# The end of a two-block transformer kernel: expert value rows summed by quarters of the width instead of into four partial sums that are folded, and a rearranged norm before the second output product

### Which function is being tuned?

```python
mixed = jnp.concatenate([rmsnorm(o_a, out_norm_swa[l]), rmsnorm(o_b, out_norm_mla[l])], axis=-1)
x = x + g_a[:, None, :] * (mixed @ w_out[l])
h = modulate(rmsnorm(x), sh_f, sc_f)
x = x + g_f[:, None, :] * peer(h, w_peer_query[l], peer_sub_keys[l], peer_expert_u[l], peer_expert_v[l])
return rmsnorm(x, final_norm)
...
# peer, for a block xb of tokens; idx are 16 experts for each of 8 heads
u = expert_u[idx]
act = jax.nn.gelu(jnp.einsum('cd,chkd->chk', xb, u).astype(jnp.float32), approximate=False)
w = (g * act).astype(xb.dtype)
return jnp.einsum('chk,chkd->cd', w, expert_v[idx])
```

### What does the change do?

The v rows of one pick now go to all four column groups, a quarter of the width (256 columns) each, in one bank, so that no partial sums are left to fold. The last eight picks are weighed by 2, 2, 2, 1 and 1, and every group is weighed as soon as allowed instead of two dots later. Residual, gate and the last norm's weight are turned into the same layout (three sets of eight products, and copies) ahead of the picks, and the last norm is taken in that layout, with its square sum in one VectorE instruction. Separately, one idle product (`stay_warm`) is put ahead of the mixed norm's sum product, and that norm's weight is multiplied in before its factor instead of after it.

```diff
-PICK_STEP = 4
+PICK_GROUPS = [(j, 4) for j in range(0, PICKS - 8, 4)] + [(j, 2) for j in range(PICKS - 8, PICKS - 2, 2)] + [(PICKS - 2, 1), (PICKS - 1, 1)]
+GROUP_OF = {j + i: g for g, (j, n) in enumerate(PICK_GROUPS) for i in range(n)}
+PROMPT = PICKS - 8
+QUARTER = D // GROUPS
...
+            act.wait_ge(s["rows_turned"], 1)
+            nc.scalar.activation(own_line[:, 0:2, :], bank[3][:, :].rearrange("p (a n) -> p a n", n=QUARTER), ACT.Copy).then_inc(s["line_set"], 1)
+            act.wait_ge(s["rows_turned"], 2)
+            nc.scalar.activation(own_line[:, 2, :], bank[4][:, 0:QUARTER], ACT.Copy).then_inc(s["line_set"], 1)
+            nc.scalar.activation(same_line[:, :, :], cst2("same_token").unsqueeze(1).broadcast_to([P, GROUPS, OWN]), ACT.Copy).then_inc(s["line_set"], 1)
+            for j, n in PICK_GROUPS:
+                act.wait_ge(s["dots_set"], j + n)
+                nc.scalar.activation(pick_w[:, j:j + n], dots[:, j:j + n], ACT.Gelu).then_inc(s["gelu_set"], 1)
 
             log_exp_tables()
-            act.wait_ge(s["v_used"], PICKS)
-            nc.scalar.activation(acc_sb[:, 0:512], acc_banks[0][:, :], ACT.Copy).then_inc(s["acc_set"], 1)
-            factors(own_features)
+            factors((rstd, bank[0][:, 0:1], 1, D))
...
+            stay_warm(bank[5], 1)
             sum_own(2 * OWN)
             stay_warm(bank[5], 1)
             pe.wait_ge(s["own_normed_set"], 1)
...
+            def turn_to_line(dst, of):
+
+                for c in range(DC):
+                    q, part = divmod(c, 2)
+                    ins = nc.tensor.matmul(dst[q * OWN:(q + 1) * OWN, part * P:(part + 1) * P], of(c), ident[:, :], start=True, stop=True)
+                return ins
+
+            turn_to_line(bank[3][:, 0:QUARTER], lambda c: own_resid[:, c, :])
+            turn_to_line(bank[3][:, QUARTER:2 * QUARTER], lambda c: gate_f[:, c:c + 1].broadcast_to([P, OWN])).then_inc(s["rows_turned"], 1)
+            turn_to_line(bank[4][:, 0:QUARTER], lambda c: vcols("final")[:, c:c + 1].broadcast_to([P, OWN])).then_inc(s["rows_turned"], 1)
...
             for j in range(PICKS):
-                if j % PICK_STEP == 0:
-                    pe.wait_ge(s["weighted_set"], j // PICK_STEP + 1)
+                pe.wait_ge(s["weighted_set"], GROUP_OF[j] + 1)
                 pe.wait_ge(rows_landed[j % ROW_SLOTS], 16 * (j // ROW_SLOTS + 1))
-                rows = slice(j % GROUPS * OWN, (j % GROUPS + 1) * OWN)
-                for half in range(2):
-                    ins = nc.tensor.matmul(acc_banks[half][rows, :], weighted[:, j, :], rows_of(j)[:, D + 512 * half:D + 512 * (half + 1)],
-                                           start=(j < GROUPS), stop=(j >= PICKS - GROUPS))
+                for q in range(GROUPS):
+                    ins = nc.tensor.matmul(expert_sum[q * OWN:(q + 1) * OWN, :], weighted[:, j, :], rows_of(j)[:, D + q * QUARTER:D + (q + 1) * QUARTER],
+                                           start=(j == 0), stop=(j == PICKS - 1))
                 ins.then_inc(s["v_used"], 1)
 
 
-            pe.wait_ge(s["acc_set"], 2)
-            fold(bank[3], acc_sb, range(DC)).then_inc(s["folded"], 1)
-            sum_own(OWN)
+            pe.wait_ge(s["line_set"], 3)
+            pe.wait_ge(s["line_squared"], 1)
+            nc.tensor.matmul(bank[0][:, 0:1], same_line[:, :, :].rearrange("p q n -> p (q n)"), line_sum[:, 0:1],
+                             start=True, stop=True).then_inc(s["norm_summed"], 1)
...
             own_squares(mixed2, 2)
+            step(nc.vector.tensor_tensor(mixed2[:, :, :], mixed2[:, :, :], over_tokens(vcols("out_norm"), DC), ALU.mult))
+            settle()
             dve.wait_ge(s["rstd_set"], 4)
             halves = mixed2[:, :, :].rearrange("p (a c) n -> p a c n", a=2)
-            step(nc.vector.tensor_tensor(halves, halves, rstds[0][:, 0:2 * OWN].rearrange("p (a n) -> p a n", n=OWN).unsqueeze(2).broadcast_to([P, 2, 4, OWN]),
-                                         ALU.mult))
-            settle()
-            nc.vector.tensor_tensor(mixed2[:, :, :], mixed2[:, :, :], over_tokens(vcols("out_norm"), DC), ALU.mult).then_inc(s["own_normed_set"], 1)
+            nc.vector.tensor_tensor(halves, halves, rstds[0][:, 0:2 * OWN].rearrange("p (a n) -> p a n", n=OWN).unsqueeze(2).broadcast_to([P, 2, 4, OWN]),
+                                    ALU.mult).then_inc(s["own_normed_set"], 1)
...
+            def weigh(g):
+                j, n = PICK_GROUPS[g]
+                dve.wait_ge(s["gelu_set"], g + 1)
+                if n == 1:
+                    nc.vector.scalar_tensor_tensor(out=weighted[:, j, :], in0=cst2("same_token"), scalar=pick_w[:, j:j + 1],
+                                                   in1=gate[:, j:j + 1].broadcast_to([P, OWN]), op0=ALU.mult,
+                                                   op1=ALU.mult).then_inc(s["weighted_set"], 1)
+                    return
...
-                if j >= PICK_STEP and j % PICK_STEP == PICK_STEP // 2:
-                    weigh(j - PICK_STEP // 2 - PICK_STEP)
-            weigh(PICKS - PICK_STEP)
-
-
+                done = j + 1 if j >= PROMPT else j
+                while weighed[0] < len(PICK_GROUPS) and sum(PICK_GROUPS[weighed[0]]) <= done:
+                    weigh(weighed[0])
+                    weighed[0] += 1
+
+
+            resid_line, gate_line, final_line = (own_line[:, i, :] for i in range(3))
+            dve.wait_ge(s["line_set"], 2)
             dve.wait_ge(s["v_used"], PICKS)
-            nc.vector.tensor_copy(acc_sb[:, 512:1024], acc_banks[1][:, :]).then_inc(s["acc_set"], 1)
-            dve.wait_ge(s["folded"], 1)
-            add_gated(bank[3], gate_f)
-            dve.wait_ge(s["own_resid_set"], 2)
-            own_squares(own_resid, 1)
+            step(nc.vector.tensor_tensor(gate_line, gate_line, expert_sum, ALU.mult))
+            settle()
+            step(nc.vector.tensor_tensor(resid_line, resid_line, gate_line, ALU.add))
+            settle()
+            nc.vector.tensor_tensor_reduce(gate_line, resid_line, resid_line, 1.0, 0.0, ALU.mult, ALU.add, line_sum[:, 0:1]).then_inc(s["line_squared"], 1)
+            step(nc.vector.tensor_tensor(resid_line, resid_line, final_line, ALU.mult))
+            settle()
             dve.wait_ge(s["rstd_set"], 6)
-            step(nc.vector.tensor_tensor(result[:, :, :], own_resid[:, :, :], over_chunks(rstd[:, 0:OWN], DC), ALU.mult))
-            settle()
-            nc.vector.tensor_tensor(result[:, :, :], result[:, :, :], over_tokens(vcols("final"), DC), ALU.mult).then_inc(s["result_set"], 1)
+            nc.vector.tensor_scalar(result[:, :], resid_line, rstd[:, 0:1], None, ALU.mult).then_inc(s["result_set"], 1)
```

More of the change, by code:

```diff
@@ L414, in build @@
         pick_w = put("pick_w", [P, PICKS])
-        acc_sb = put("acc_sb", [P, D])
+        own_line = put("own_line", [P, 3, QUARTER])
+        same_line = put("same_line", [P, GROUPS, OWN])
+        line_sum = put("line_sum", [P, 1])
         own_add = put("own_add", [P, DC, OWN])
-        result = put("result", [P, DC, OWN])
+        result = put("result", [P, QUARTER])
         assert top[0] <= ffn_end
@@ L436, in build @@
             gate_shift_set gate_exp_set expert_set dots_set gelu_set weighted_set v_used
-            acc_set folded result_set out_stored vector_step scalar_step cond_landed
+            rows_turned line_set line_squared result_set out_stored vector_step scalar_step cond_landed
         """.split()
@@ L467, in vcols @@
             return vec[:, at:at + n]
+        shift_a, scale_a, gate_a, shift_f, scale_f, gate_f = (modv[:, k * DC:(k + 1) * DC] for k in range(6))
         def over_tokens(cols, n):
@@ L524, in build @@
         query_banks = [[bank[6], bank[7]], [bank[1], bank[0]]]
-        acc_banks = [bank[1], bank[2]]
+        expert_sum = bank[2][:, 0:QUARTER]
         def rows_of(j):
@@ L550, in _ @@
             sp.wait_ge(s["result_set"], 1)
-            sp.dma_start(out, result[:, :, :]).then_inc(s["out_stored"], 16)
+            sp.dma_start(out, result[:, :]).then_inc(s["out_stored"], 16)
             sp.wait_ge(s["out_stored"], 16)
@@ L904, in _ @@
             nc.scalar.activation(gate[:, :], gate[:, :], ACT.Exp).then_inc(s["gate_exp_set"], 1)
-            for j in range(0, PICKS, PICK_STEP):
-                act.wait_ge(s["dots_set"], j + PICK_STEP)
-                nc.scalar.activation(pick_w[:, j:j + PICK_STEP], dots[:, j:j + PICK_STEP], ACT.Gelu).then_inc(s["gelu_set"], 1)
+            act.wait_ge(s["rows_turned"], 1)
[6 more added lines that the diff above has]
+                nc.scalar.activation(pick_w[:, j:j + n], dots[:, j:j + n], ACT.Gelu).then_inc(s["gelu_set"], 1)
             log_exp_tables()
-            act.wait_ge(s["v_used"], PICKS)
-            nc.scalar.activation(acc_sb[:, 0:512], acc_banks[0][:, :], ACT.Copy).then_inc(s["acc_set"], 1)
-            factors(own_features)
+            factors((rstd, bank[0][:, 0:1], 1, D))
         @block.tensor
@@ L1648, in _ @@
```

(34 more changed lines are left out.)

### Where does the old version spend its time?

The page is one execution under the profiler, slowest core; times in us unless marked ns, Lnnn a source line. Parts: engine busy times, 40 slices in busy tenths (PEclk is TensorE's granted clock), DMA queues, the critical chain, the costliest instruction groups (busy, mean ns, idle before and its releaser), DMA issues.

```text
span 533.6 us, 7632 instructions; the slowest of 8 cores (525.6 to 533.7 us)
## 1 busy us (share of the span) xinstructions
PE 431.9 (81%) x2988; PEld 341.3 (64%) x2988; DVE 336.1 (63%) x701; ACT 199.3 (37%) x395; POOL 78.8 (15%) x115
## 2 busy tenths in 40 slices
PE   7799999899999999999999999989889502222235
PEld 2679986566789999999999999779533300000002
DVE  0766788763678878778787773673532994434443
ACT  3653235964576253443524333564312110000001
POOL 3400020000300111011110000004000632433100
PEclk9599999989999999999999999999989756656557
DMA  7999989100799999999998554409992699999980
GB/s 231 305 256 317 306 239 302 40 2 1 210 325 337 343 314 337 337 330 327 339 322 294 179 173 147 138 20 299 340 354 93 184 310 346 340 334 353 337 314 10
DMA packets 32883, 134.51 MB, mean 252 GB/s; under 512 B 3952, under 2 KB 4336, under 8 KB 28496
## 3 DMA queue, kind: packets, MB, share of 16 engines
q0 software_dynamic: 14704, 71.63, 41.3%
q1 hardware_dynamic: 18000, 62.35, 35.8%
q10 hardware_dynamic: 144, 0.06, 0.1%
HBM read 133.87 MB, written 0.16 MB: 251 GB/s over the span
## 4 chain that ended last, share of the span: by engine, by line
PE 64%; DMA 17%; DVE 8%; ACT 5%; issue 3%; POOL 2%; SPq 0%; POOLq 0%; DVEq 0%; ACTq 0%
PE psum L1094 15%; PE psum L965 11%; PE psum L967 11%; PE psum L966 11%; DMA front_rows<-experts,expert 7%; DMA back_rows<-experts,expert 5%; PE psum L1366 2%; DMA ada_slots<-w_ada 2%; DMA ring<-weights 2%; PE psum L1066 2%; PE psum L1052 2%; PE psum L1195 2%; DMA cond<-cond_row 1%; POOL front_rows L609 1%; PE psum L1204 1%
## 5 line engine op out<-in xcount | busy, mean ns | idle before, releaser
L965 PE MATMUL psum<-x_high,w_high 128*128 128x256 f32 (+1 forms) x528 | 152.1, 288 | 4.2 <-DVE x_low L1431 3.4
L967 PE MATMUL psum<-x_high,ring_low 128*128 128x256 f32 (+1 forms) x528 | 149.9, 284 | 0.0
L966 PE MATMUL psum<-x_low,w_high 128*128 128x256 f32 (+1 forms) x528 | 149.7, 284 | 0.0
L1394 DVE TENSOR_TENSOR ring_low<-ring,w_high 128x1024 fp32r<-128x1024 f32 x96 | 116.5, 1218 | 13.1 <-ACT w_high L657 13.1
L965 PEld LDWEIGHTS psum<-x_high,w_high 128*128 128x128 f32 x528 | 100.7, 191 | 9.7 <-issue 7.6
L657 ACT ACTIVATE w_high<-ring 128x1024 fp32r<-128x1024 f32 x96 | 98.8, 1052 | 18.1 <-DMA ring<-weights 10.0
L966 PEld LDWEIGHTS psum<-x_low,w_high 128*128 128x128 f32 x528 | 100.8, 191 | 1.0 <-issue 0.2
L967 PEld LDWEIGHTS psum<-x_high,ring_low 128*128 128x128 f32 x528 | 100.7, 191 | 0.0
L1366 PE MATMUL psum<-front_rows,weighted 128*32 128x512 f32 x80 | 19.8, 959 | 51.1 <-DVE weighted L1882 51.1
L1366 PEld LDWEIGHTS psum<-front_rows,weighted 128*32 128x32 f32 x80 | 3.8, 153 | 63.1 <-DVE weighted L1882 56.7
L796 ACT ACTIVATE silu_sb<-psum 128x256 f32<-128x256 f32 x22 | 8.5, 387 | 95.4 <-PE psum L967 95.4
(11 more groups left out here) (284 smaller groups left out, 617.6 us busy)
## 6 DMA issues: line engine op xcount, KB each, us to landing
ring<-weights SPq DMA_DIRECT2D x110, 512.0 KB, 10.7
ada_later<-w_ada POOLq DMA_DIRECT2D x36, 512.0 KB, 9.7
ada_slots<-w_ada POOLq DMA_DIRECT2D x12, 512.0 KB, 8.8
late<-weights POOLq DMA_DIRECT2D x12, 512.0 KB, 23.9
ring<-weights_q SPq DMA_DIRECT2D x8, 384.0 KB, 2.9
bias<-bias_line POOLq DMA_DIRECT2D x3, 512.0 KB, 14.0
small_sb<-small POOLq DMA_DIRECT2D x1, 1536.0 KB, 15.1
x_in<-x_t SPq DMA_DIRECT2D x4, 272.0 KB, 7.5
```

The costliest lines, as they stand in the source:

```text
L965: nc.tensor.matmul(b[:, 0:n], cut_cols(high, c), xh, start=(c == 0), stop=False)
L966: nc.tensor.matmul(b[:, 0:n], cut_cols(high, c), xl, start=False, stop=False)
L967: ins = nc.tensor.matmul(b[:, 0:n], cut_cols(low, c), xh, start=False, stop=(c == DC - 1))
L1394: nc.vector.tensor_tensor(ring_low[:, u % RING, :], ring[:, u % RING, :], w_high[:, n % HIGHS, :].bitcast(F32), ALU.subtract).then_inc(s[" ...
```

### How fast was the old version?

| What | Value |
| --- | --- |
| Median of 3 runs | 537.72 us (536.5 to 538.36) |
| The profiled execution's own time | 535.75 us |
| Span of its slowest core (core 3) | 533.7 us |
| Spans of the eight cores | 525.6 to 533.7 us |
| PE / DVE / ACT busy | 81% / 63% / 37% of the span |
| Share of DMA busy, 432 to 444 us, 456 to 468 us, 492 to 504 us | 0.99, 0.98, 1.00 |
| Moved in those stretches | 328, 339, 341 GB/s |
| Share of DMA busy, 408 to 420 us | 0.07 |
| First gather issued / last dot starts / last VectorE instruction starts | 416.47 / 519.72 / 531.01 us |

### Faster or slower?

The edit saved 1.0% of the run time.

The changed kernel takes 531.4 us (median of 4 runs, 531.1 to 533.3) where the kernel before takes 537.11 us (median of 4, 536.42 to 538.36). The ratio is 0.9899, 95% interval 0.9867 to 0.993: 5.7 us (1.1%) faster by the medians. In nearly every execution of the experiments further down, those of the kernel before too, the cores of one die show a lower granted clock and take longer than those of the other, so each kernel there is compared only with those that ran beside it.

The account below looks back on a forecast made before the run. From about 420 us to the last dot, gathers were taken to fill the DMA engines, leaving their start and the end to count. The end's 5.9 us plus the mixed norm's 0.6 off 537.7 gave 531.2 us, range 529.2 to 533.2.

Parts of the forecast that it names:

- from 420 us on gathers fill the DMA engines: Gathers up to the last dot: DMA share 0.98 to 1.00, so earlier weighing or slot freeing doesn't move the last landing.
- The end, 5.9 us forecast: Last dot to last instruction: sooner first read saves 1.95 us, shorter work after it 3.95, together 5.9 on every core.
- The first read: VectorE's first read of the sums: 1.6 us after the last dot's end instead of 3.6, 1.95 us sooner.
- From the read to the end: First read of the sums to the last instruction's end: 2.95 us instead of 6.9, saving 3.95 us.
- The rival: products of one pick don't overlap: Products into four column groups: each pick costs 3.4 us, four times as much, holding slots; about 540 us; slower 0.02.
- I count 0.6 us net, and it reaches the start of the gathers.: Mixed norm: a higher clock gives up to 1.7 us, sum perhaps 0.2 later; net 0.6 us sooner at the gathers' start.
- the new idle product may push the sum back by 0.2 us: Mixed norm: the added idle product on TensorE may delay the sum product by 0.2 us.
- Sum: Whole kernel: 5.9 us at the end plus 0.6 at the mixed norm, 6.5 off 537.7, giving 531.2 us.

Follow-up runs that it names:

- the first four experiments: Against the kernel before (563.41 us): new end only, 556.58 us; mixed norm's part only, 563.11; half query tiles, 559.97; half query tiles with mixed norm's part, 558.97.

### Why was the prediction right, and which step was not?

**The main cause.** The kernel is 5.7 us faster (537.11 to 531.4, ratio 0.9899, 0.9867 to 0.993) because what follows the last gathered row became shorter: from the start of the last dot to the end of the last VectorE instruction it takes 6.07 us on every core instead of 11.40 to 12.35 (mean 11.75). With that end alone, and the mixed norm as before, the kernel took 556.58 us where the kernel before beside it took 563.41; with only the mixed norm's part changed it took 563.11.

**What bounds it.** It was said that from 420 us on gathers fill the DMA engines and that weighing sooner doesn't move the last landing. From the first gather to the last dot it takes 102.55 us before and 103.17 after; with the picks weighed in fours and two dots later again, but all else as changed, it took 103.30, and the whole change beside it 104.08. On the slowest core after the change the share of DMA busy is 0.97 to 1.00 from 432 to 516 us. That step held.

**The end, 5.9 us forecast, 5.68 measured.** The first read was put 1.6 us after the last dot's end and came after 1.8 (524.40 to 526.20), against 3.6 before; the parts named for it, 0.5 for gelu and the weighing and 0.9 for the products, add up to 1.4 and measured 0.58 and 1.08, with 0.14 more until VectorE reads. From the read to the end 2.95 us were forecast and 3.04 measured, against 6.9. That is two 128x256 instructions of 0.42, a fused square sum of 0.42 where two instructions took 0.43 and 0.58, the sum product 0.56, two activations of one column (0.26 and 0.20) and one last instruction of 0.35; copies, fold and one multiply are gone. With the quarters but the picks in groups of four, the last dot to the end took 7.78 us: the layout gives 3.97 us, the small last groups 1.71.

**The rival: products of one pick don't overlap.** The last pick's eight matrix instructions on four column groups took 1.08 us together, while one of them takes 0.63 (mean of the group), so they run side by side as those of four picks did. The rival had put a pick at 3.4 us. The Trainium skill, "TensorEngine Tiling (Array Packing)", section "Key Properties", says that tiles operate independently and can load weights and multiply in parallel; the trace agrees.

**The step that failed: "I count 0.6 us net, and it reaches the start of the gathers."** This was said of the mixed norm, where an idle product fills TensorE's gap and one VectorE instruction leaves the chain. Both halves of it missed. More was won there than counted: the 32 instructions of the output product ran at a granted clock of 1.00 on all eight cores, where before seven of eight began below it (0.53 to 0.82 over their first 4 us), and the way from the mixed copy (the attention's output leaving PSUM) to the query products fell from a mean of 14.79 to 13.10 us, 1.69 less. In the five profiled kernels that have this part, it took 3.57 to 3.66 us on all 40 cores from the start of the output product to the fold, the product that adds up its partial sums; in the three without it, 3.57 on four cores and 3.93 to 5.54 on the other 20. No run separates the idle product from the rearranged norm, so which of the two keeps the clock up is not shown.

But the gain didn't reach the gathers: from the query products to the first gather it took 15.40 us instead of 13.29. The query products need a weight that arrives in 16 tiles of 512 KB, and four of these are issued only as the output product frees their places. After the change those four were issued 1.70 us sooner behind the mixed copy (the first of them at 6.07 instead of 7.77 us, in the mean), and yet the last one landed 17.68 us behind it instead of 17.48. The first gather then follows that landing by 10.60 to 10.61 us on all eight cores before and on seven of eight after, so the landing sets when the gathers start, and what TensorE gains ahead of it is spent waiting. The eighth core, the slowest, took 12.30 us for that way: it came out of its waits, up to 2.1 us ahead of a weight load, at a granted clock of 0.52, which is 1.7 us of its own and 0.2 of the mean. Up to about 3 us before the landing the DMA engines are busy with a share of 0.94 to 1.00 in the mean over the cores, in both kernels; in the last two microseconds it falls to 0.53 and 0.13 before and to 0.34 and 0.06 after, so the very last piece doesn't wait for full engines but for the few that still carry a rest. Why that rest comes so late is open.

With those tiles halved, so that none is late, the step from the query products to the first gather took 11.45 to 11.47 us on all cores, and the same change then brought its 0.88 us whole to the first gather. The time went the same way, 559.97 to 558.97 us, which is little beside the scatter of these runs. With whole tiles the mixed norm's part alone left the time where it was (563.41 and 563.11). The sign stood in the trace of the kernel before, where the weight loads of the query products wait for ring tiles, here on core 3:

```profile
404.65 0.11 PEld L1195 LDWEIGHTS psum<-ring,own_h 128*32 128x32 f32 x1 [0.30 <-DMA ring<-weights]
...
405.91 0.11 PEld L1195 LDWEIGHTS psum<-ring,own_h 128*32 128x32 f32 x1 [0.72 <-DMA ring<-weights]
```

The forecast should have read them as the sign that this stretch ends with the DMA; on core 4 one such wait is 1.59 us.

The forecast also said that the new idle product may push the sum back by 0.2 us. That occurred on one core: core 3 after the change had a granted clock of 0.50 there, its sum product started 1.76 us after the mixed copy instead of 1.52, and its output product 3.99 us after it instead of 3.17 on the seven others.

**Sum.** 5.68 at the end and nothing from the mixed norm (1.69 won, 2.11 lost) make 5.3 us by the stages (4.6 with the 0.62 us more of the gathers), 5.7 by the medians; 6.5 were forecast, so 531.2 us against 531.4. That these two lie so near each other is luck: the 0.6 us that the mixed norm was to bring didn't come, and the median of the kernel before, 537.72 us in the three runs before, was 0.6 lower, 537.11, in the four that go with the result.

**Open.** The first gather to the last dot took 0.62 us more after. Over the eight profiled kernels its mean ranges from 102.36 to 104.08 with no order by what was changed, and no run isolates it. Nor is the exact size of what is lost settled. At the lower clock the step from the query products to the first gather took a mean of 16.16 us with the whole change, 15.10 with it but groups of four, 15.26 with the mixed norm's part alone and 14.62 with the end alone, there 16.2 to 16.7 on single cores. From the mixed copy to the first gather the six profiled kernels with whole tiles took 28.08 and 29.23 us without the mixed norm's part and 28.32 to 29.26 with it.

### What carries over to other kernels?

When a stage is bound by transfers, as the gathers are here, the time behind its last landing is paid in full: make the last group of work as small as the layout permits, accumulate in the layout in which the result is stored, and turn the constants and the residual into it ahead of the wait. Before a stage is made faster, read what its successor waits for: if it waits for the last of a row of transfers, ask whether that one lands sooner too; here it didn't, and the gain stopped there, although the waits on the slowest core were only 0.3 to 0.7 us in the trace of before. And judge such a stage by all cores: its slowest core changes from one execution to the next.

### What was not expected of the hardware?

On four cores of one die, VectorE came 3 to 6 us later to its first dot in every kernel with the new end: 22.5 to 23.2 us after the first gather on cores 0 to 3 after the change, against 17.8 to 18.3 everywhere else and in all kernels without the new end; in the later profiles of the end alone, of the whole change and of the groups of four it was 21.5 to 23.7 us on cores 4 to 7. Core 0 after the change, in the timeline:

```profile
427.23 0.27 PE L1375 MATMUL psum<-ident,vec 128*32 128x128 f32 x1 [1.06 <-issue]
...
430.08 0.18 DVE L1838 CAST top_if<-top_i 128x16 f32<-128x16 uint32 x1 [1.69 <-issue]
```

The last set of turning products, 0.68 us for sixteen instructions on core 5, comes there in pieces with 0.4 to 1.1 us of "issue" between them: the engine waits for nothing that the profile names. So it is on core 2. On cores 1 and 3 the turning products run through, and only VectorE has gaps, of up to 1.8 and 1.2 us, so these products alone can't be the cause. It cost nothing, as it lay behind the gathers: from the first gather to the last dot those four cores took 101.76 to 103.59 us, the other four 102.39 to 104.07. Its cause was not tried.

The kernel before took 537.11 us beside the result and 563.41 us beside the experiments. The mean granted clock of cores 0 to 3 was 0.88 to 0.91 there and 0.81 to 0.84 here, while the gathers took the same 102 to 104 us in the mean. The difference lies ahead of them: the first gather came at a mean of 414 us there and, in the kernels profiled beside the first four experiments, at 433 to 436 here.
